# Three stages of a diffusion step under one block, and another order of the input's own units

## The edit

One block now spans the norm, input and attention stages. In place of the barriers each engine waits for named semaphores: own_l at the start of the input stage, and for attention a list (inputs_read) ahead of what overwrites the input stage's memory, while TensorE waits, bank by bank, for the last reader of the bank. The clearing of semaphores moves into attention's GpSimd program. OWN_BEFORE loses the x2 unit before the seventh u unit, so that all four x2 units follow the last u unit; the rotation of q moves from position 15 to 13, its swap goes ahead of the store, and the filter net's parts move two positions earlier (NET_AT, W3_AT), the own sum too (OWN_BOTH_AT). Left out of the diff: the three semaphores var, std and rstd become one, root, with counts 1 to 3, and the stages take `block` as an argument, `st.clears` and the semaphores `tab_in` move with it.

```diff
@@ -79,10 +79,6 @@
         return [self.sem(n) for n in names.split()]
     def block(self):
-        if self.clears:
-            self.nc.clear_and_free_semaphores(USED)
-            USED.clear()
         return self.ctx.enter_context(self.nc.Block(no_gpsimd_drain=True))
@@ -297,8 +293,10 @@
                 for n in range(2):
                     for c in range(2):
                         at = slice(512 * c, 512 * (c + 1))
-                        products(pe, g.u_bank[n][:, at], g.w_hi[:, n, k], g.w_lo[:, n, k], h_hi[:, k, at], h_lo[:, k, at],
-                                 k == 0, k == KD - 1)
+                        mm = products(pe, g.u_bank[n][:, at], g.w_hi[:, n, k], g.w_lo[:, n, k], h_hi[:, k, at],
+                                      h_lo[:, k, at], k == 0, k == KD - 1)
+                if k == KD - 1:
+                    mm.then_inc(g.first_mm, 1)
             pe.wait_ge(net_in, 64)
             for i in range(len(NET)):
@@ -541,7 +539,7 @@
 U_ALL = 2 * CHT
 OWN_UNITS = [("q", n) for n in range(HEADS)] + [("x2", n) for n in range(CHT)]
-OWN_BEFORE = (2, 2, 2, 2, 1, 0)
+OWN_BEFORE = (2, 2, 2, 2, 0, 0)
 GATES = 2 * KD
 IN_START = 2
@@ -564,11 +562,11 @@
     TAP_AT = {IN_START: 0, IN_START + 1: 1} | {UNITS.index(("u", n)) + 1: n for n in range(IN_START, U_ALL)}
     TURN = {j + 2: n for j, n in TAP_AT.items()}
     Q_LAST = max(j for j, (kind, _) in enumerate(UNITS) if kind == "q")
-    ROTATE_AT = min(j for j in range(Q_LAST + 2, N) if UNITS[j][0] == "u")
+    ROTATE_AT = Q_LAST + 1
     MODS = {}
     left = REST
     for j in range(IN_START, N):
-        some = min(left, 0 if UNITS[j][0] != "u" or j == ROTATE_AT else 4)
+        some = min(left, 0 if UNITS[j][0] != "u" else 4)
         MODS[j] = range(REST - left, REST - left + some)
         left -= some
     MODS[N - 1] = range(MODS[N - 1].start, REST)
@@ -602,13 +600,24 @@
             "x2_done spill ada_dot swp_in q_cosed q_rot q_h q_l prep_in prep_sum parts_h parts_l "
             "prep_out")
-        NET_AT, W3_AT, OWN_BOTH_AT = IN_START + 4, IN_START + 10, N - 2
-        block = st.block()
+        NET_AT, W3_AT, OWN_BOTH_AT = IN_START + 2, IN_START + 8, N - 4
         def made(eng, j):
             if j >= IN_START:
                 eng.wait_ge(unit_mm, j - IN_START + 1)
+            else:
+                eng.wait_ge(g.first_mm, 1)
+        def inputs_read(eng):
+            for sem, count in ((conv_done, U_ALL), (turned, 2 * U_ALL), (moved, 2 * U_ALL), (turned_out[0], 16 * U_ALL // 2),
+                               (turned_out[1], 16 * U_ALL // 2), (unit_mm, N - IN_START), (own_sum, len(OWN_AT)),
+                               (x2_done, CHT), (spill, 32), (q_l, 1), (ada_dot, REST)):
+                eng.wait_ge(sem, count)
+        g.inputs_read = inputs_read
+        g.in_unit_mm, g.in_conv, g.in_own_sum, g.in_moved, g.in_q_l = unit_mm, conv_done, own_sum, moved, q_l
         @block.sync
         def _(sp):
@@ -618,13 +627,14 @@
                 sp.dma_start(wa[n % AB][:], g.d["w_adaT"][ADA_FIRST + n]).then_inc(ada_in[n % AB], 16)
             loaded = 0
+            sp.wait_ge(g.own_l, KD)
             for j in range(IN_START + RAW, N + AHEAD):
                 weights_load(sp, g, j)
                 if j == IN_START + RAW:
                     for dst, src in ((mask_own, g.d["mask_own"]), (q_cos, g.d["q_cos"]), (q_sin, g.d["q_sin"])):
                         sp.dma_start(dst[:], src).then_inc(const_in, 16)
                     sp.dma_start(f_raw[:], g.net).then_inc(prep_in, 16)
-                elif j == NET_AT + 8:
+                elif j == NET_AT + 9:
                     sp.wait_ge(prep_out, 32)
                     sp.dma_start(w3_raw[:], g.d["filt_w3"]).then_inc(prep_in, 16)
                 at = j - AHEAD
@@ -639,26 +649,28 @@
         @block.gpsimd
         def _(pool):
+            pool.wait_ge(g.own_l, KD)
             def store_turned(n):
                 pool.wait_ge(moved, 2 * n + 2)
                 c = n % CHT
                 pool.dma_start(g.z[n // CHT, :, :, c * P:(c + 1) * P], turned_sb[n % 2][:]).then_inc(turned_out[n % 2], 16)
             for j in range(IN_START, N):
+                if j == Q_LAST + 1:
+                    pool.wait_ge(own_sum, OWN_AT.index(Q_LAST) + 1)
+                    for b in range(4):
+                        dst, src = slice(32 * b, 32 * b + 32), slice(32 * (b ^ 1), 32 * (b ^ 1) + 32)
+                        pool.dma_start(swp[dst], q[src]).then_inc(swp_in, 16)
                 if j in TURN:
                     store_turned(TURN[j])
-                for i, at, hi, lo in ((0, NET_AT + 3, f_hi[:], f_lo[:]), (1, W3_AT + 3, w3_hi[:], w3_lo[:])):
+                for i, at, hi, lo in ((0, NET_AT + 2, f_hi[:], f_lo[:]), (1, W3_AT + 3, w3_hi[:], w3_lo[:])):
                     if j == at:
                         pool.wait_ge(parts_l, i + 1)
                         for x, half in enumerate((hi, lo)):
                             pool.dma_start(g.parts[2 * i + x], half if i == 0 else half.rearrange("p o c -> p (o c)")
                                            ).then_inc(prep_out, 16)
-                if j == Q_LAST + 2:
-                    pool.wait_ge(own_sum, OWN_AT.index(Q_LAST) + 1)
-                    for b in range(4):
-                        dst, src = slice(32 * b, 32 * b + 32), slice(32 * (b ^ 1), 32 * (b ^ 1) + 32)
-                        pool.dma_start(swp[dst], q[src]).then_inc(swp_in, 16)
             for s in range(2):
                 pool.wait_ge(turned_out[s], 16 * U_ALL // 2)
@@ -674,6 +686,7 @@
                         mm = pe.transpose(turn_bank[half][:, i * P:(i + 1) * P], folded[n % 2][:, at:at + P], g.ident[:])
                     mm.then_inc(turned, 1)
+            pe.wait_ge(g.own_l, KD)
             for j in range(IN_START, N):
                 kind, n = UNITS[j]
                 s = j % SLOTS
@@ -699,7 +712,7 @@
         @block.scalar
         def _(act):
             def upper(j):
-                if j - SLOTS >= IN_START:
+                if j >= SLOTS:
                     made(act, j - SLOTS)
                 weights_upper(act, g, j)
@@ -735,6 +748,7 @@
                 act.activation(x2[:, n], u2[n % 2][:, 1:1 + OW], ACT.Identity, scale=cw[:, U_ALL + n, 1:2],
                                bias=cw[:, U_ALL + n, 3:4]).then_inc(x2_mid, 1)
+            act.wait_ge(g.own_l, KD)
             upper(IN_START + 1)
             upper(IN_START + 2)
             for j in range(IN_START, N + 2):
@@ -744,8 +758,7 @@
                 if j < N:
                     upper(j + AHEAD)
                 if j in TAP_AT:
-                    if last == "u":
-                        made(act, j - 1)
+                    made(act, UNITS.index(("u", TAP_AT[j])))
                     weigh_middle(TAP_AT[j])
                 if j - 2 >= IN_START:
                     before, m = UNITS[j - 2]
@@ -860,7 +874,7 @@
                     ins.then_inc(q_cosed, 1)
                     dve.wait_ge(q_cosed, 1)
                     dve.tensor_tensor(q[:], q[:], swp[:], ALU.add).then_inc(q_rot, 1)
-                if j == ROTATE_AT + 3:
+                if j == ROTATE_AT + 2:
                     dve.wait_ge(q_h, 1)
                     dve.tensor_tensor(g.q_lo[:], q[:], g.q_hi[:], ALU.subtract).then_inc(q_l, 1)
             dve.wait_ge(ada_dot, REST)
@@ -1025,8 +1037,15 @@
             return score_bank(i) if i < FIRST - 1 else proj[i % 2][:]
         def bank_free(eng, i):
             if i - 2 >= FIRST - 1:
                 chunk_free(eng, i - 2)
+            elif i < 4:
+                eng.wait_ge(g.in_conv, U_ALL - 1 + i // 2)
+            elif i == 4:
+                eng.wait_ge(g.in_own_sum, len(OWN_UNITS))
+            else:
+                eng.wait_ge(g.in_moved, 2 * U_ALL)
         @block.sync
         def _(sp):
@@ -1056,7 +1075,9 @@
                 sp.wait_ge(v_evac, 4 * (h // 2) + 1)
                 sp.dma_start(g.new_v[h], v[:, h % V_RING, PAST // P:PAST // P + CTX // P]).then_inc(nv_out[h % V_RING], 16)
+            sp.wait_ge(g.lo_done, BEFORE + AHEAD)
             load(3)
+            g.inputs_read(sp)
             for dst, src in ((cos, g.d["k_cos"]), (sin, g.d["k_sin"])):
                 sp.dma_start(dst[:], src).then_inc(tables_in, 16)
             cache_k(0)
@@ -1111,10 +1132,17 @@
         @block.gpsimd
         def _(pool):
+            g.inputs_read(pool)
+            pool.wait_ge(g.lo_done, BEFORE + AHEAD)
             for n in range(LATER):
                 if n:
                     pool.wait_ge(ada_dot, n)
                 pool.dma_start(wa[:], g.d["w_adaT"][ADA_FIRST + ADA_INPUTS + n]).then_inc(ada_in, 16)
+            for sem, count in ((tables_in, 32), (k_h, 1), (k_l, 1), (qk[0], 1), (qk[1], 1)):
+                pool.wait_ge(sem, count)
+            nc.clear_and_free_semaphores(USED)
+            USED.clear()
             pool.wait_ge(chunk_mm, len(CHUNKS))
```

(51 more changed lines are left out.)

## The computation

```python
h = _rmsnorm(x, norm1_g) * (1.0 + scale1) + shift1
proj = h @ w_in
q, k, v, u_hy, gates = jnp.split(proj, SPLITS, axis=-1)
q_att = _rope2d(q, L)
k_all = jnp.concatenate([ctx_kv[0], _rope2d(k, L)], axis=1)
v_all = jnp.concatenate([ctx_kv[1], v], axis=1)
o_attn = _diff_attention(q_att, k_all, v_all, lam, lam_init, attn_subln_g)
u = _short_conv(u_hy, conv_w, conv_b)          # 3 taps along the tokens
v, x1, x2 = jnp.split(u, 3, axis=-1)           # 512 channels each
z = x1 * _fftconv(v, hf[:, 0], hy_bias[0])     # hf: the filter net's output, by rfft
o_hy = x2 * _fftconv(z, hf[:, 1], hy_bias[1])
x = x + gate1 * ((g_attn * (o_attn @ w_br_attn) + g_hy * (o_hy @ w_br_hy)) @ w_out)
x = x + gate2 * (jnp.square(jax.nn.relu(h2 @ w_up)) @ w_down)
```

## Baseline

| | us |
|---|---|
| median of 3 runs | 1057.3 |
| lowest and highest of them | 1054.91, 1133.88 |
| profiled execution, its own time | 1059.16 |
| its span on the slowest core (core 0) | 1057.4 |
| spans of cores 0 to 7 | 1057.4, 1048.9, 1053.0, 1050.4, 1051.6, 1039.5, 1046.3, 1042.1 |

### One profiled run, no edit

The page is one execution under the profiler, slowest core; times in us unless marked ns, Lnnn a source line. Parts: engine busy times, 40 slices in busy tenths (PEclk is TensorE's granted clock), DMA queues, the critical chain, the costliest instruction groups (busy, mean ns, idle before and its releaser), DMA issues. The chain is left out here.

```text
span 1057.4 us, 13914 instructions; the slowest of 8 cores (1039.5 to 1057.4 us)
## 1 busy us (share of the span) xinstructions
PE 917.0 (87%) x5302; PEld 805.6 (76%) x5302; DVE 663.9 (63%) x1040; ACT 363.2 (34%) x600; POOL 101.0 (10%) x140
## 2 busy tenths in 40 slices
PE   3485999759999999998985794999798988799996
PEld 1464888648899889897874573888687987799996
DVE  5996556742775657653567745665666147899652
ACT  5543233221433424332341243120111226576540
POOL 0000001010000000001001440332132000000000
PEclk9877888879999999999997786889888988799998
DMA  8925797451343423329535177786477678477730
GB/s 247 332 74 150 202 287 244 129 195 51 110 110 82 113 81 95 91 70 320 159 106 170 69 242 262 231 251 199 137 225 259 229 225 310 127 243 244 265 105 27
DMA packets 59498, 186.86 MB, mean 177 GB/s; under 512 B 8487, under 2 KB 14345, under 8 KB 58922
## 3 DMA queue, kind: packets, MB, share of 16 engines
q1 hardware_dynamic: 45930, 135.70, 40.9%
q0 software_dynamic: 13504, 50.29, 14.9%
HBM read 160.07 MB, written 21.00 MB: 171 GB/s over the span
## 5 line engine op out<-in xcount | busy, mean ns | idle before, releaser
L2377 DVE TENSOR_TENSOR tl_wlo<-hy_raw,tl_whi 128x1024 fp32r<-128x1024 f32 x72 | 86.6, 1220 | 5.5 <-ACT tl_whi L2324 5.5
L2324 ACT ACTIVATE tl_whi<-hy_raw 128x1024 fp32r<-128x1024 f32 x72 | 75.4, 1053 | 25.4 <-PE tl_b L113 16.5
L1440 DVE TENSOR_REDUCE at_nmax<-at_s 86x1 f32<-86x1280 f32 x32 | 46.1, 1481 | 55.3 <-PE at_s L1182 54.1
L102 PE MATMUL own_u<-sequence_hhi,sequence_whi 128*128 128x512 f32 x128 | 55.9, 436 | 23.5 <-DVE ip_folded L795 14.0
L157 DVE TENSOR_TENSOR sequence_wlo<-sequence_raw,sequence_whi 128x1024 fp32r<-128x1024 f32 x36 | 43.6, 1219 | 41.6 <-ACT sequence_whi L152 41.5
L1352 ACT ACTIVATE at_e<-at_s,at_nmax 86x1280 f32<-86x1280 f32 x32 | 42.3, 1324 | 78.2 <-DVE at_nmax L1440 42.1
L102 PE MATMUL at_proj<-sequence_whi,sequence_hhi 128*128 128x256 f32 x224 | 65.5, 292 | 0.0
L152 ACT ACTIVATE sequence_whi<-sequence_raw 128x1024 fp32r<-128x1024 f32 x36 | 37.8, 1061 | 77.4 <-DMA sequence_raw<-in_w_inputs 59.1
L104 PE MATMUL at_proj<-sequence_whi,sequence_hlo 128*128 128x256 f32 x224 | 63.3, 282 | 0.0
L103 PE MATMUL at_proj<-sequence_wlo,sequence_hhi 128*128 128x256 f32 x224 | 63.3, 282 | 0.0
L111 PE MATMUL tl_b<-tl_hop,tl_whi 128*128 128x344 f32 x256 | 47.9, 330 | 7.8 <-DVE tl_hop L2436 7.8
(11 more groups left out here) (327 smaller groups left out, 2435.2 us busy)
## 6 DMA issues: line engine op xcount, KB each, us to landing
hy_raw<-in_w_tail SPq DMA_DIRECT2D x84, 512.0 KB, 4.9
hy_tab<-in_hy_tab POOLq DMA_DIRECT2D x48, 512.0 KB, 4.7
sequence_raw<-in_w_inputs SPq DMA_DIRECT2D x20, 512.0 KB, 8.8
ip_wa<-in_w_adaT SPq DMA_DIRECT2D x19, 512.0 KB, 9.2
sequence_raw<-in_w_kv SPq DMA_DIRECT2D x16, 512.0 KB, 4.2
at_gw<-in_w_gates SPq DMA_DIRECT2D x16, 512.0 KB, 5.3
s_spec<-fi_ob SPq DMA_DIRECT2D x28, 256.0 KB, 2.3
hy_spec<-s_spec SPq DMA_DIRECT2D x14, 512.0 KB, 5.3
```

The source lines that it names most:

```text
L102: pe.matmul(out, w_hi, x_hi, start=first, stop=False)
L1440: dve.tensor_reduce(nmax[0:QT, m:m + 1], scores[m][0:QT, 0:KEYS], AX.X, ALU.max, negate=True).then_inc(maxed[m], 1)
L2324: act.activation(w_hi[j % SLOTS][:], raw[j % RAW][:], ACT.Copy).then_inc(hi_done, 1)
L2377: dve.tensor_tensor(w_lo[j % SLOTS][:], raw[j % RAW][:], w_hi[j % SLOTS][:], ALU.subtract).then_inc(lo_done, 1)
```

## Forecast, written ahead of the run

TensorE was taken to set the pace, idle at stage handovers. Terms 11.4 + 1 + 1 - 2 - 1 = 10.4 us, about 10 after later losses, off 1057.3 gave 1047 us, range 1038 to 1056 eight times in ten.

## Measured

Run time went down by 1.1%.

| | before | after |
|---|---|---|
| median of the timed runs, us | 1057.3 | 1046.02 |
| ratio, with its 95% interval | | 0.9889 [0.9854, 0.9924] |
| profiled execution: span of the slowest core, us | 1057.4 | 1041.1 |

The kernel became 1.1% faster, 11.3 us by the medians. One run of each kernel (1133.88 and 1112.11 us) was disturbed and counts in its median but not in the ratio; the other four of the kernel after lie between 1041.84 and 1047.14 us. The spans of the two profiled executions differ by more, 16 us; later sections take the timed ratio for the size and the traces for the place.

The account below looks back on a forecast made before the run.

Parts of the forecast that it names:

- The 11.4 us of idle time at the handover would go: Between input stage and attention: TensorE's 11.43 us wait before the first attention matmul mostly goes, counted as 11.4 us gained.
- The first chunk at half clock, 1 us: Start of attention: the first chunk ran cold, about 7.3 us against 6.15 for the second; 1 us more gained.
- An earlier start of the input stage, 1 us: Start-to-input boundary: TensorE is held by weight load and convolution, so the earlier load gains only 1 us.
- The eighth u unit later by 2 us, the tail longer by 1: End of the input stage: the new order starts u7 some 2 us later and lengthens the tail, costing 1 us.
- 10% given back in later stages: After attention: attention passes on nearly all the gain, but the filter and Hyena stages may give 10% back.
- The way to the other side: Input stage: rotation, three modulation products and a late slot delay u7 and tail by 11 us; time stays at 1058.

Follow-up runs that it names:

- first pair of runs: The kernel before and the unchanged kernel after, as first timed side by side: 1057.3 and 1046.02 us, ratio 0.9889.
- second run of the kernel after: The kernel after, unchanged, timed again on one chip with the kernel of the waits and old order: 1038.36 us, ratio 0.9902 to the kernel before.
- first run of the kernel after: The kernel after as first timed against the kernel before: 1046.02 us, ratio 0.9889.

## Looking back

### Why the prediction was right, and where its terms were off

The prediction was 1047 us, within 1038 to 1056; measured were 1046.0, ratio 0.9889 [0.9854, 0.9924]. The main cause of the gain is that TensorE no longer waits for the end of the input stage before its first attention product. One added wait shows it: with TensorE made to wait, in the kernel after, for the last x2 result and for the stores, it stands 8.2 us (median of the cores), the ratio is 1.0004 [0.9977, 1.0032], and the first attention matmul follows the last x2 result by 5.2 us as it did before (5.1).

- **The 11.4 us of idle time at the handover would go.** Right. The first attention matmul follows TensorE's last input work directly (the 11.4 us are those of core 0; the median of the cores is 10.9). The prediction counted VectorE's last work, its store "and then the barrier". The barrier had no share to be seen: with the barrier and the semaphore clearing away and the wait for that work and its stores kept, nothing was gained.
- **The first chunk at half clock, 1 us.** The mechanism was right, the size too small. From the first attention matmul to the first score product it is 36.7 us with the barrier and 34.4 without it, in both cases with the new order (medians of the cores, both beside a kernel before of 1048 to 1049 us): 2.3 us. In the first pair of runs it is 36.8 and 35.2, 1.6 us, as four cores of the kernel after had a lower clock there without any wait. The estimate set the first chunk against the second, which in the kernel before ran at a granted clock of 0.84 itself (core 0, 234.9 to 241.1 us).
- **An earlier start of the input stage, 1 us.** About that or less: the third u unit, which is held there, starts at 99.2 before and 97.9 after, and at 98.2 to 98.9 in the other kernels with the waits, where the new order with the barriers has 99.1. It is held by the load of a unit, as before.
- **The eighth u unit later by 2 us, the tail longer by 1.** The sum of 3 was close, 3.4 us by the medians of the kernel after and the one with the old order on one chip, but most of it sits in the first part. The eighth u unit starts 4.3 us later there, and from its start to the first attention matmul it is 28.8 us with the new order and 28.1 with the old (core by core, then the median). With the rotation alone put back at its old position the eighth u unit starts at 184.8, where three executions with the new order have 187.0 to 188.0 and two with the old order 183.3 and 184.7; so the rotation is the larger part of the delay.
- **10% given back in later stages.** Not seen in attention, open behind it. Between the kernel with the barriers and the one without, both with the new order and on different chips, the gain is 11.5 us at the first score product, 11.8 at the last gate product and 11.5 in the median span of the profiled executions (1037.2 and 1025.7). The timed ratios, 0.9992 and 0.9902, lie 9.4 us apart, so a loss of some 2 us in the later stages isn't excluded.
- **The way to the other side**, by which the new order would eat the whole gain, is a true mechanism at a third of its price: 3 to 4 us and not 11. Of its three parts (the rotation, three modulation products, a unit's part that comes late) only the rotation was run by itself.

The sum of about 10 us came close to the measured 11.3 in part because two terms were off against each other: what the clock gives back was too small by up to 1.3 us, and what the new order costs by up to 1.

What the prediction didn't see is that the two halves of the change pull against each other. With barriers the new order costs nothing (0.9992 [0.9962, 1.0021]), since TensorE waits for VectorE's tail in any case, whose last result starts at 219.7 with either order. With the waits only TensorE's own end counts, and the order delays that. The waits with the old order took 0.9853 [0.981, 0.9896] and, on one chip with the kernel after at 0.9902 [0.9886, 0.9918], 0.9870 [0.985, 0.989].

### What to carry to other kernels

Ahead of a stage boundary, ask of each engine what its first instruction of the next stage truly reads or overwrites; here TensorE needed only banks that had been read, and waited for stores to memory that others reuse. Take away that wait and not only the barrier: the barrier itself cost nothing to be measured. After such a change look again at orders that were neutral under the barrier: work that was free in the shadow of another engine's tail now counts where it delays the engine that sets the pace, so VectorE work which that engine doesn't need belongs behind the operation that releases it. Here one profiled run shows it for the rotation; for the modulation products it is only read from the trace.

### What the runs showed of the hardware

The price of standing still is more than the idle time. In the kernel with the new order and the barriers, core 0, in windows (length; busy us of the engines; granted clock, DMA share, GB/s):

```profile
210.90:218.90 8.00, 0.24 (x4) 0.11 (x2) 3.32 (x9) 1.26 (x3) 0.84 (x1) 0.73 0.55 198
218.90:222.00 3.10, 3.10 (x7) 2.45 (x8) 0.00 (x0) 0.00 (x0) 0.56 (x1) 0.50 0.59 201
222.00:255.90 33.90, 33.22 (x186) 29.00 (x184) 9.09 (x12) 4.72 (x6) 0.00 (x0) 0.96 0.28 95
```

and in the second run of the kernel after, core 0, from the first attention matmul to the first score product, which are the last two windows above:

```profile
212.90:247.30 34.40, 33.51 (x195) 29.42 (x193) 12.32 (x21) 5.76 (x9) 1.41 (x2) 1.00 0.48 157
```

After 8 us with hardly any work the granted clock is 0.50, the 1.2 GHz level, and goes back to 2.4 GHz some us later; without the gap it is 1.00 throughout. The Trainium skill (TensorE: Matmul & The Clock Gate, "What's actually happening") says that the throttled state is the default and that activity releases it; these windows agree. All 8 cores of the two runs say the same: this stretch takes 36.4 to 37.2 us at a mean clock of 0.92 to 0.94 with the gap, and 34.4 at 1.00 without it. But in the first run of the kernel after, cores 0 to 3 had 0.92 and 36.0 to 36.1 us with no gap ahead, and cores 4 to 7 had 1.00 and 34.4, so the clock can be lower here for another reason too, which no run shows. Even the 4.68 us wait ahead of the eighth u unit in the first run of the kernel after (core 0) ends in a first matmul of 0.77 us, while the first attention matmul, after no wait, takes 0.42.

Of stores: the 5 us between the last x2 result and the release are nearly all the time that the two stores issued together (344 KB and 688 KB) take to land, 2.4 and 4.1 us from their issue on core 0 of the kernel before and 4.1 and 5.8 in the kernel with the wait of TensorE added. The Trainium skill (DMA: Bandwidth & Descriptors, "Latency and other measured facts") puts the fixed part of a transfer's cost down to the receipt from the target memory and says that it grows with load there; no run here parts it from the transfer itself.

The kernel before also took 1057.3, 1047.8 and 1049.3 us in three sessions, a spread nearly as large as the whole effect; only kernels timed on the same chip could be set against each other.
